# Gathering v by expert slot instead of by token, summing it with diagonal stationaries, and a third group of four rows for u

**Trace summary.** One profiled execution on the slowest core, in us unless ns is written; L12 is line 12 of the kernel. 1 busy time (PEld: TensorE's weight loads), 2 busy tenths in 40 slices (PEclk: granted clock), 3 DMA queues, 4 the chain that ended last, 5 costly groups with the idle time before them and its releaser, 6 DMA issues.

```text
span 5192.8 us, 53205 instructions
## 1 busy us (share of the span) xinstructions
PE 3294.4 (63%) x16918; PEld 1700.9 (33%) x16918; DVE 2503.8 (48%) x6026; ACT 594.0 (11%) x1574; POOL 2113.5 (41%) x2221
## 2 busy tenths in 40 slices
PE   6699656798688657876865666666643373433345
PEld 3355335576567443222322222222211041100000
DVE  2011233644213576656556666566676554455520
ACT  1000122322000100001001222222200010000000
POOL 0000100100000144666665555555565654567766
PEclk8899876999799878988987888788866556655557
DMA  5912543301445697999999999999999999999999
GB/s 200 318 58 74 181 130 93 90 19 33 165 150 173 225 345 292 411 411 404 413 410 397 396 397 376 379 398 396 378 374 404 408 411 414 412 404 408 395 373 361
DMA packets 579444, 1567.68 MB, mean 302 GB/s; under 512 B 72537, under 2 KB 241721, under 8 KB 577322
## 3 DMA queue, kind: packets, MB, share of 16 engines
q0 software_dynamic: 305664, 1110.68, 54.4%
q1 hardware_dynamic: 218586, 351.88, 19.4%
q10 hardware_dynamic: 54960, 102.27, 5.8%
HBM read 1495.59 MB, written 117.67 MB: 311 GB/s over the span
## 4 chain that ended last, share of the span: by engine, by line
DMA 22%; PE 18%; DVE 13%; POOL 12%; issue 7%; SPq 3%; ACT 1%; ACTq 0%; another core or an unknown queue 0%; DVEq 0%; POOLq 0%
DMA peer_ub<-in_peer_u,peer_eid 12%; DVE peer_ub L2529 8%; POOL peer_ub L2409 6%; DMA peer_vb<-in_peer_v,peer_eidT 5%; POOL peer_vb L2428 5%; PE peer_acc L2653 4%; PE peer_bank L2101 4%; PE peer_bank L1237 2%; SPq L1545 2%; PE peer_bank L2129 1%; PE peer_psc L1252 1%; DMA peer_arena<-in_w_out 1%; PE peer_bank L2153 1%; POOL peer_ub L2428 1%; PE peer_psc L2104 1%
## 5 line engine op out<-in xcount | busy, mean ns | idle before, releaser
L2529 DVE CUSTOM_DVE_ANT_0 peer_ub<-peer_ub,peer_xp 128x1024 f32<-128x1024 f32 x1056 | 1228.7, 1216 | 717.0 <-DMA peer_ub<-in_peer_u,peer_eid 675.8
L2409 POOL DMA_INDIRECT peer_ub<-in_peer_u,peer_eid x1024 | 996.4, 973 | 1228.2 <-DVE peer_act_in L2529 582.3
L2653 PE MATMUL peer_acc<-peer_vb,peer_Z 128*32 128x512 f32 x4000 | 764.7, 879 | 895.5 <-DMA peer_vb<-in_peer_v,peer_eidT 894.9
L2428 POOL DMA_INDIRECT peer_vb<-in_peer_v,peer_eidT x1000 | 971.8, 972 | 508.8 <-issue 274.5
L2653 PEld LDWEIGHTS peer_acc<-peer_vb,peer_Z 128*32 128x32 f32 x4000 | 124.8, 139 | 1288.1 <-DMA peer_vb<-in_peer_v,peer_eidT 1018.5
L268 PE MATMUL proj_acc<-w_in,xT 128*128 128x436 f32 x1152 | 428.1, 535 | 42.4 <-DMA w_in<-in_w_in 39.1
L2101 PE MATMUL peer_bank<-peer_arena 128*128 128x256 f32 (+1 forms) x1152 | 356.3, 462 | 84.2 <-issue 55.3
L1237 PE MATMUL peer_bank<-ident,peer_arena 128*128 128x128 f32 x1024 | 219.2, 320 | 162.8 <-DVE peer_arena L1422 130.1
L268 PEld LDWEIGHTS proj_acc<-w_in,xT 128*128 128x128 f32 x1152 | 221.0, 192 | 249.3 <-issue 244.2
L2101 PEld LDWEIGHTS peer_bank<-peer_arena 128*128 128x128 f32 x1152 | 222.5, 195 | 211.3 <-issue 190.5
L488 POOL TENSOR_TENSOR lat_ytmp<-lat_y,lat_ytab 128x192 f32<-128x192 f32 x36 | 21.7, 602 | 639.6 <-DMA lat_ytab<-in_rope_dil 637.4
(11 more groups left out here) (406 smaller groups left out, 4125.8 us busy)
## 6 DMA issues: line engine op xcount, KB each, us to landing
peer_arena<-in_gate_blocks SPq DMA_DIRECT2D x72, 512.0 KB, 3.3
peer_arena<-in_cache_mla ACTq DMA_DIRECT2D x256, 144.0 KB
peer_arena<-in_cache_mla SPq DMA_DIRECT2D x256, 144.0 KB
out<-in_cache_dil ACTq DMA_DIRECT2D x8, 4088.0 KB, 86.9
peer_arena<-in_query_blocks SPq DMA_DIRECT2D x48, 512.0 KB, 6.7
peer_arena<-in_cache_dil SPq DMA_DIRECT2D x144, 128.0 KB, 11.2
peer_ub<-in_peer_u,peer_eid POOLq DMA_INDIRECT x1024
peer_vb<-in_peer_v,peer_eidT POOLq DMA_INDIRECT x1000
```

The source lines that it names most:

```text
L2409: pool.indirect_dma_start(ub[n % RING_U][e][:, :], None, a.peer_u, bass.IndirectOffsetOnAxis(ap=at, axis=0)).then_inc(u_loaded[n % RING_U] ...
L2428: pool.indirect_dma_start(rows[e][:, :], None, a.peer_v, bass.IndirectOffsetOnAxis(ap=eidT[t % 2][:, token:token + 1], axis=0)).then_inc(l ...
L2529: ins = dve.tensor_tensor_reduce(out=ub[n % RING_U][e][:, :], in0=ub[n % RING_U][e][:, :], in1=xp[:, :], scale=1.0, scalar=0.0, op0=ALU.mu ...
L2653: mm = pe.matmul(acc[c][e * NS:(e + 1) * NS, :], Z[:, e, j, :], rows[e][:, c * 512:(c + 1) * 512], start=(j == 0), stop=(j == V_TURNS(t) - 1))
```

**Old kernel.**

| what | value |
|---|---|
| median of 3 runs | 5186.27 us (5185.36 to 5196.89) |
| the profiled execution, its time | 5194.44 us |
| its span in the trace | 5192.8 us |
| TensorE matmul busy | 3294.4 us (63%) |
| TensorE weight load busy | 1700.9 us (33%) |
| VectorE busy | 2503.8 us (48%) |
| ScalarE busy | 594.0 us (11%) |
| GpSimd busy | 2113.5 us (41%) |
| mean granted TensorE clock | 0.783 of full speed |
| gathers (software queue) | 1110.68 MB, 54.4% of 16 DMA engines' span |

**Task.**

```python
def peer(x, w_pq, sub_keys, u_tab, v_tab):
    ...
    def block(xb):
        q = (xb @ w_pq).reshape(PEER_BLOCK, PEER_HEADS, 2, PEER_QDIM // 2)
        s = jnp.einsum('thpe,pke->thpk', q, sub_keys).astype(jnp.float32)
        s1, i1 = lax.top_k(s[:, :, 0], PEER_TOPK)
        s2, i2 = lax.top_k(s[:, :, 1], PEER_TOPK)
        ...
        best, j = lax.top_k(cand, PEER_TOPK)
        eidx = jnp.take_along_axis(cidx, j, axis=-1).reshape(PEER_BLOCK, PEER_HEADS * PEER_TOPK)
        gate = jax.nn.softmax(best, axis=-1).reshape(PEER_BLOCK, PEER_HEADS * PEER_TOPK)
        u = u_tab[eidx]
        a = jax.nn.gelu(jnp.einsum('td,tkd->tk', xb, u).astype(jnp.float32), approximate=False) * gate
        return jnp.einsum('tk,tkd->td', a.astype(xb.dtype), v_tab[eidx])
```

**Modification.** The rows of v are gathered by slot, like those of u: one indirect DMA brings one expert row for each of the 128 tokens, and v's turn n follows u's turn n at a lag of one turn instead of a whole tile. The stationary of each of the four matmuls of a half turn is now a 128 x 128 diagonal matrix of coefficients (32 columns wide for the folded sample tile), and all four accumulate into the same 128 output partitions. The gelu, the coefficients and the four diagonals are computed every turn, for that turn's four slots, by ScalarE (gelu, diagonals) and VectorE (coefficients); two groups of four diagonals are kept. The transposes of expert numbers and of coefficients, the table Z, and the use of u's buffers for the last rows of v go away. u has three groups of four buffers instead of two, and its gathers stand half a turn earlier in GpSimd's order. The whole has 265 places of a turn instead of 296; the merge and sample streams keep their places in turns.

```diff
-    RING_U, RING_V = 2, 2
+    RING_U, RING_V, RING_D, LAG = 3, 2, 2, 1
...
-    U_TURNS = lambda t: SPAN if t < LAST else NS // G
-    V_TURNS = lambda t: SPAN if t < LAST else NS // G
+    GELU, COEF, DIAG = 0.5, 0.75, 0.9
+    TURNS = lambda t: SPAN if t < LAST else NS // G
...
-        gl_s = sb("gl_s", [NS, SLOTS])
-        Z = sb("Z", [P, 4, NS, NS])
+        diag = [sb(f"diag{u}", [P, G, P]) for u in range(RING_D)]
...
-        LATE = (LAST - 1) * SPAN + 12
-        v_places = [(vb[u], v_loaded[u]) for u in range(RING_V)] + [(ub[u], v_late[u]) for u in range(RING_U)]
-        v_place = lambda n: n % RING_V if n < LATE else (n - LATE) % len(v_places)
-        v_uses = lambda n: sum(v_place(k) == v_place(n) for k in range(n + 1))
...
+        taken = lambda t, j: slice(j * G, j * G + G)
+        slots = lambda t, j, e: slice(j * G + e, j * G + e + 1)
+        numbers_of = lambda t: eid_s if t == LAST else eid[t % 2]
...
                     for t in range(LAST + 1):
-                        yield (t + 1) * SPAN + 4
+                        yield t * SPAN + 4
...
                     for t in range(LAST + 1):
-                        for j in range(U_TURNS(t)):
+                        for j in range(TURNS(t)):
                             n = t * SPAN + j
-                            yield n - 3
+                            yield n - 3.5
                             if j == 0:
                                 pool.wait_ge(s.chosen, t + 1 + CREDIT)
                                 if t == LAST:
-                                    pool.wait_ge(own.eid_s_ready, QUARTERS)
+                                    pool.wait_ge(own.sample_spread, 2 * QUARTERS)
                             if n >= RING_U:
                                 pool.wait_ge(own.dotted, n - RING_U + 1)
                             for e in range(G):
-                                at = (eid_s if t == LAST else eid[t % 2])[:, j * G + e:j * G + e + 1]
-                                pool.indirect_dma_start(ub[n % RING_U][e][:, :], None, a.peer_u, bass.IndirectOffsetOnAxis(ap=at, axis=0)
+                                pool.indirect_dma_start(ub[n % RING_U][e][:, :], None, a.peer_u,
+                                                        bass.IndirectOffsetOnAxis(ap=numbers_of(t)[:, slots(t, j, e)], axis=0)
                                                         ).then_inc(u_loaded[n % RING_U], 16)
 
                 def rows_of_v():
                     for t in range(LAST + 1):
-                        for j in range(V_TURNS(t)):
+                        for j in range(TURNS(t)):
                             n = t * SPAN + j
-                            yield n + SPAN - 2.5
-                            if j == 0:
-                                pool.wait_ge(own.eidT_ready, t + 1)
-                            if LATE + RING_V <= n < LATE + RING_V + RING_U:
-                                pool.wait_ge(own.dotted, LAST * SPAN + U_TURNS(LAST))
-                            elif n >= LATE + RING_V:
-                                pool.wait_ge(own.v_used, n - len(v_places) + 1)
-                            elif n >= RING_V:
+                            yield n + LAG - 2.5
+                            if n >= RING_V:
                                 pool.wait_ge(own.v_used, n - RING_V + 1)
-                            rows, loaded = v_places[v_place(n)]
                             for e in range(G):
-                                token = e * NS + j if t < LAST else e * 8 + j
-                                pool.indirect_dma_start(rows[e][:, :], None, a.peer_v,
-                                                        bass.IndirectOffsetOnAxis(ap=eidT[t % 2][:, token:token + 1], axis=0)
-                                                        ).then_inc(loaded, 16)
-
...
-                pool.memset(Z[:, :, :, :], 0.0).then_inc(own.zeroed, 1)
+                                pool.indirect_dma_start(vb[n % RING_V][e][:, :], None, a.peer_v,
+                                                        bass.IndirectOffsetOnAxis(ap=numbers_of(t)[:, slots(t, j, e)], axis=0)
+                                                        ).then_inc(v_loaded[n % RING_V], 16)
...
+                    if k > 1:
+                        dve.wait_ge(own.v_used, (k - 1) * SPAN)
+                        dve.wait_ge(own.diag_ready, (k - 1) * SPAN)
...
-                        yield n + 0.32
-                        dve.wait_ge(own.gelu_ready, t + 1)
-                        if t:
-                            dve.wait_ge(own.coef_turned, t)
-                        gates = gate[t % 2][:, :, :].rearrange("p h k -> p (h k)")
-                        if t < LAST:
-                            dve.tensor_tensor(coef[:, :], gl[:, :], gates, ALU.mult).then_inc(own.coef_ready, 1)
-                        else:
-                            for q in range(QUARTERS):
-                                dve.tensor_copy(gl_s[:, q * NS:(q + 1) * NS], gl[q * NS:(q + 1) * NS, 0:NS]).then_inc(own.gl_s_ready, 1)
-                            dve.wait_ge(own.gl_s_ready, QUARTERS)
-                            dve.tensor_tensor(coef[0:NS, :], gl_s[:, :], gates[0:NS, :], ALU.mult).then_inc(own.coef_ready, 1)
+
+                def coefficients():
+                    for t in range(LAST + 1):
+                        gates = gate_s if t == LAST else gate[t % 2].rearrange("p h k -> p (h k)")
+                        for j in range(TURNS(t)):
+                            n = t * SPAN + j
+                            yield n + COEF
+                            if j == 0:
+                                dve.wait_ge(s.chosen, t + 1 + CREDIT)
+                                if t == LAST:
+                                    dve.wait_ge(own.sample_spread, 2 * QUARTERS)
+                            if t:
+                                dve.wait_ge(own.diag_ready, n - SPAN + 1)
+                            dve.wait_ge(own.gelu_ready, n + 1)
+                            dve.tensor_tensor(coef[:, taken(t, j)], gl[:, taken(t, j)], gates[:, taken(t, j)], ALU.mult).then_inc(own.coef_ready, 1)
...
                     for t in range(LAST + 1):
-                        yield t * SPAN + U_TURNS(t) - 0.7
-                        act.wait_ge(own.dotted, t * SPAN + U_TURNS(t))
-                        if t:
-                            act.wait_ge(own.coef_ready, t)
-                        n = SLOTS if t < LAST else NS
-                        act.activation(gl[:, 0:n], act_in[:, 0:n], ACT.Gelu).then_inc(own.gelu_ready, 1)
-                        yield t * SPAN + U_TURNS(t) + 0.12
-                        act.wait_ge(own.coef_turned, t + 1)
-                        if t:
-                            act.wait_ge(own.v_used, t * SPAN)
...
-                        diagonals = Z[:, :, :, :].rearrange("p j i k -> p j (i k)")[:, :, 0:(n - 1) * (NS + 1) + 1:NS + 1]
-                        act.copy(diagonals, pc_t[:, 0:4 * n].rearrange("p (j i) -> p j i", j=4)).then_inc(own.Z_ready, 1)
+                        for j in range(TURNS(t)):
+                            n = t * SPAN + j
+                            yield n + GELU
+                            if t:
+                                act.wait_ge(own.coef_ready, n - SPAN + 1)
+                            act.wait_ge(own.dotted, n + 1)
+                            act.activation(gl[:, taken(t, j)], act_in[:, taken(t, j)], ACT.Gelu).then_inc(own.gelu_ready, 1)
+
+                def diagonals():
+                    for t in range(LAST + 1):
+                        width = P if t < LAST else NS
+                        mask = r.ident if t < LAST else fold
+                        for j in range(TURNS(t)):
+                            n = t * SPAN + j
+                            yield n + DIAG
+                            if n >= RING_D:
+                                act.wait_ge(own.v_used, n - RING_D + 1)
+                            act.wait_ge(own.coef_ready, n + 1)
+                            for e in range(G):
+                                ins = act.activation(diag[n % RING_D][:, e, 0:width], mask[:, 0:width], ACT.Copy, scale=coef[:, slots(t, j, e)])
+                            ins.then_inc(own.diag_ready, 1)
 
...
                 def sums():
                     for t in range(LAST + 1):
-                        yield t * SPAN + U_TURNS(t) - 0.65
-                        pe.wait_ge(own.coef_ready, t + 1)
-                        if t:
-                            pe.wait_ge(own.Z_ready, t)
-                        if t < LAST:
-                            pe.transpose(pc_t, coef[:, :], r.ident).then_inc(own.coef_turned, 1)
-                        else:
-                            pe.transpose(pc_t[:, 0:NS], coef[0:NS, :], r.ident[0:NS, 0:NS]).then_inc(own.coef_turned, 1)
-                        for j in range(V_TURNS(t)):
+                        width = P if t < LAST else NS
+                        for j in range(TURNS(t)):
```

(94 more changed lines are left out.)

7 lines of the change are left out of this document (1 added, 6 removed).

**Effect.** Slower: a run takes 7.3% more time than it did.

The changed kernel takes 5571.07 us (median of 4 runs, 5556.93 to 5581.73) where the kernel before takes 5190.67 us beside it: a ratio of 1.0731, 95% interval 1.0702 to 1.0759. It is some 380 us slower; 50 us slower was forecast, with a range up to 5420 us.

A forecast was written before the change was run, and what follows sets the result against it. It took the DMA engines to bound the kernel from 2000 us on. With 147 us lost to added TensorE time less 80 us won, about 65 us slower, 5250 us; it predicted 5240 us, range 5090 to 5420 us.

The forecast's parts named there:

- What bounds the kernel before: From 2000 us on, the DMA engines bound the old kernel: share 1.00 to 1.03 at 397 to 409 GB/s.
- TensorE's added time: 7.7 us of v matmuls a turn: With 128 output partitions the v matmuls run one after another, 0.48 us each: 7.7 us a turn.
- The 2.9 us given for a turn of the old ones: In the kernel before, a turn's 16 v matmul records, run side by side at 191 ns each, take about 2.9 us.
- A busier TensorE gets a higher clock: TensorE's granted clock rises with its load: 0.88 at 77% busy, 0.60 at 37%.
- The gain: v starts with u, 60 us at the start and 20 at the end: Removing v's lag fills idle DMA: 60 us between 1724 and 2100 us, some 20 us at the end.
- Behind the sample work the DMA bounds again: After 3800 us a turn's gathers, about 10.3 us, cover 7.7 us of matmuls, so DMA bounds it.
- 8% lost to chains between engines: Allowance on TensorE's time per turn, raising 14.6 and 12.5 us to 15.9 and 13.6 us.
- 0.9 us a turn taken off for the clock, 13.4 to 12.5 us: In the stretch after 2600 us, a higher TensorE clock cuts a turn's work from 13.4 to 12.5 us.
- The merge stage ahead of it, about 121 us lost: Ahead of the attention: 101 us lost over 44 turns from 2000 to 2600 us, about 20 in the first turns.
- The way to the faster side, about 5110 us: Clock rises to full, matmuls fit between other work, DMA stays full: about 5110 us; chance of faster 0.36.

**Why the prediction was wrong.**

The main cause of the measured outcome is that the v matmuls' stationaries became 128 columns wide, so that the four matmuls of a half turn share all output partitions. They run one after another instead of side by side, and that raises the v matmuls' busy time from 802.8 to 2095.2 us for 4224 records, 0.19 to 0.50 us each. With the stationaries cut back to 32 columns, each in its own quarter of the output partitions, and all else as changed (it leaves out three quarters of the sums), the kernel took 5136.18 us instead of 5571.07; with the old kernel's stationaries widened, and all else as before, it took 5643.78 us instead of 5190.67. Narrowness alone does not help: the changed kernel's sample tile has 32-column stationaries that all write the same partitions, and takes 0.47 us a record. The Trainium skill's page "TensorEngine Tiling (Array Packing)", section "Theoretical Speedup", gives up to fourfold where the stationary has at most 32 columns. The trace agrees with "up to": side by side the eight records of half a turn took 1.07 us and one after another 3.60 us, both at the full clock of 2.4 GHz, 3.4 times as long; over the whole kernels, at mean clocks of 0.78 and 0.89, it is 2.6 times.

Point by point:

- *What bounds the kernel before.* Right: the DMA, at 388 GB/s and a share of 1.02 in the latent attention.
- *TensorE's added time: 7.7 us of v matmuls a turn.* Right: 2095.2 us over 264 turns are 7.9 us. (The 2.9 us given for a turn of the old ones should be 3.1, 16 times 0.191; no sum used it.)
- *A busier TensorE gets a higher clock.* Right: the mean granted clock went from 0.783 to 0.888. From 4400 to 4800 us it was 0.83 at 73% busy, where it had been 0.60 at 37%. What the sum made of it is another matter, as said below.
- *The gain: v starts with u, 60 us at the start and 20 at the end.* Right in direction and a third too large: with narrow stationaries the change ends 54 us ahead (5136.18 against 5190.67 us), not 80.
- *Behind the sample work the DMA bounds again.* Right: a share of 0.99 from 4400 us on, and of all that wide stationaries cost the changed kernel only 38 us fall behind the latent attention.
- *8% lost to chains between engines.* Wrong, and this is the step that failed. The forecast took TensorE as a budget: its busy time per turn divided by 0.92, so 13.6 us a turn in the sample attention and 26 us lost there. No row was given for the 8%. Measured: 17.8 us a turn (1266.5 us over 71), and 267 us more than the same kernel with narrow stationaries takes. TensorE was idle for 22% of it, 3.9 us a turn where 1.1 was allowed: the old kernel's 337 us of idle time there were to shrink to some 80, and 280 us stayed. In the trace 234 of them end with copies by VectorE and ScalarE, none with the arrival of rows of v. What was missing is that a matmul block is also a delay for everything queued behind it on TensorE. The attention's chain goes transpose, copy on VectorE or ScalarE, product, copy, and it meets a block of some 4 us twice a turn where it met 1 to 2 us. With the eight matmuls of a turn in one block the attention took 1383.5 us, in two blocks 1266.5, placed one by one 1174.8 (there the first also stands earlier in the turn). About half of these differences is idle time (346, 280 and 240 us); the rest is the clock (0.82, 0.86 and 0.91), which made the same matmuls last 1037, 987 and 935 us.
- *0.9 us a turn taken off for the clock, 13.4 to 12.5 us.* Too much, the smaller part of the miss. TensorE's busy time in the attention was 13.9 us a turn: the clock rose only from 0.81 to 0.86 there, and the v matmuls alone took 8.1 us a turn.
- *The merge stage ahead of it, about 121 us lost.* Close in total, 130 us more than with narrow stationaries, but partly by luck. From 2000 us to the start of the attention TensorE was 93% busy, so an 8% allowance suited that stage. Yet from 2000 to 2600 us a turn took 14.2 us where 15.9 was forecast, and 12.2 us with narrow stationaries where the forecast's base was 13.6; a smaller loss per turn than forecast, over more turns (some 90 up to the attention, where the forecast had 44 and the first few).
- *The way to the faster side, about 5110 us.* It did not come about: the clock averaged 0.97 ahead of the attention and 0.86 in it, and the DMA share fell to 0.84 there. Even with narrow stationaries, which leave the DMA full throughout (5136 us), the kernel did not get there.

The forecast left out ScalarE's table loads, which rose from 49 to 251. With an exponential in place of the gelu 152 of them went, and the kernel was 18 us faster. The Trainium skill's page "ScalarE: Activation LUTs", section "What ACT_TABLE_LOAD costs", gives about 1283 ns for a load; the trace agrees with 1283 ns. By the 2.66 us with the drain that this page of the Trainium skill gives, 152 loads would be an estimated 404 us of ScalarE. No run here shows the drain by itself. Of the 195 us that the trace shows for these loads, at most 18 were on the path.

What stays open: how the 267 us divide between TensorE's plain added time and the delay of the chains, and whether the longer blocks lower the clock themselves or only go with it. Even placed one by one, the matmuls leave the attention 175 us longer than the narrow ones do (1174.8 against 999.4 us), with TensorE 80% busy and the DMA share at 0.90.

**What to carry to other kernels.**

Four matmuls with 32-column stationaries run side by side if they write four different quarters of the output partitions, and one after another if they write the same ones. A layout that makes the stationary 128 wide gives this up (3.60 against 1.07 us for half a turn here), so its price has to be compared with the DMA time of a turn before buffers and lags are. Where short chains between engines share TensorE with such work, the sum of busy times is only a lower bound. The length of the longest uninterrupted block counts too, and placing its matmuls singly between the others' instructions is cheap to try (109 us here). A percentage for chain losses that suits a stage of long products (7% idle ahead of the attention) doesn't carry over to a stage of transposes and copies (22%): read there how much of the old idle time ends with copies, for that part is not free to be filled.

**What the runs showed of the hardware.**

- Four fp32 matmuls with 32-column stationaries overlap if they write different quarters of the output partitions: 796.2 us busy for 4224 records of 865 ns, against 2095.2 us for the same number of records of 650 ns with 128 columns. Written to the same 32 partitions they do not: 60.3 us for 128 records of 628 ns.
- GpSimd issues the gathers of both rings in one order, so a wait for one ring also holds the other. With two groups for u and three for v, waits for u's buffers rose from 271.6 to 1408.7 us and the kernel took 200 us longer.
- The idle share of TensorE does not tell its mean clock by itself. In the latent attention the clock was 0.91, 0.86 and 0.82 at idle shares of 20, 22 and 25% (wide stationaries, one by one, in two blocks, in one), but 0.82 also at 34% (narrow ones). These are means of stretches at 1.2 and at 2.4 GHz.
